# Row loads asked for behind the states, weight casts behind groups of projections, in a streaming hybrid encoder layer

## The diff under test

SyncE now stores the `z_sc` rows of the strip before ahead of asking for the rows two strips ahead, and asks for those only once the states of strip s are through TensorE (`s_mm`). GpSimd no longer issues casts between the norms of the next strip and between the residual rows; for each of strips 4 to 7 it issues six, each when one more group of the next strip's projections has been written, and two after the residual rows. The bodies of the transfers, their number and their sizes are the same.

```diff
@@ SyncE
                 for s in range(NPREV, NSTRIP):
                     if s > NPREV + 1:
                         store_hT(s - 2)
+                    if s > NPREV:
+                        store_z1(s - 1)
                     if s + 2 < NSTRIP:
+                        sp.wait_ge(s_mm, s + 1)
                         for m in range(TILES[s + 2]):
                             load_x(4 * (s + 2) + m)
-                    if s > NPREV:
-                        store_z1(s - 1)
                     load_xr(s)
@@ GpSimd, ln0_apply
                         pl.tensor_scalar(out=xb[:, m, :], in0=x_tile(t)[0][:], scalar1=rstd0[:, t:t + 1],
                                          scalar2=nmr0[:, t:t + 1], op0=ALU.mult, op1=ALU.add).then_inc(ln0_ap, 1)
-                        if s >= 5:
-                            for k in range(m, 4, TILES[s]):
-                                cast(2 * row0(s - 1) + k)
@@ GpSimd, residual
                         pl.tensor_tensor(out=xr[r % 4][:], in0=xr[r % 4][:], in1=G0a[:], op=ALU.mult).then_inc(xr_g, 1)
-                        cast(2 * row0(s) + 4 + m)
@@ GpSimd, loop over strips
                     if s > NPREV:
                         ln1(s - 1)
+                    if s < SAMP:
+                        for k, n in enumerate((0, 1, 2, 3, 8, 9) if s == NPREV else (4, 5, 6, 7, 8, 9)):
+                            wait_acc_written(pl, ("proj", s + 1, n))
+                            cast(8 * (s - NPREV) + k)
                     residual(s)
+                    if s < SAMP:
+                        cast(8 * (s - NPREV) + 6)
+                        cast(8 * (s - NPREV) + 7)
                     if s + 2 < NSTRIP:
                         ln0(s + 2)
```

## What the kernel has to compute

```
xp = layer_norm(x_prompt);  xs = layer_norm(x_sample)          # rows of 1024
q, k, v, u = split(x @ w_in)                                   # 512 | 128 | 128 | 512
a = sink_attention(q, k, v) over a window of own chunk + 2 chunks of 64
s, new_state = s5_mixer(u, h0, ...)     # complex diagonal scan over positions, GELU, GLU
mix = concat(a, s) @ w_out
h = layer_norm(DN_ALPHA * x + mix)
g, up = split(h @ w_gate_up)                                   # 1024 x 5632
y = layer_norm(DN_ALPHA * h + (silu(g) * up) @ w_down)
```

## Where the time went without the edit

| | |
|---|---|
| time, median of 3 runs | 1136.03 us (1133.97 to 1244.65) |
| profiled execution, its own time | 1137.81 us |
| span of its slowest core | 1136.3 us (core 0) |
| spans of the 8 cores | 1117.8 to 1136.3 us |
| busy share: PE, DVE, ACT, POOL | 83%, 47%, 33%, 24% |
| mean granted TensorE clock | 0.909 to 0.920 |

### Its profile

One profiled execution on the slowest core, in us unless ns is written; L12 is line 12 of the kernel. 1 busy time (PEld: TensorE's weight loads), 2 busy tenths in 40 slices (PEclk: granted clock), 3 DMA queues, 4 the chain that ended last, 5 costly groups with the idle time before them and its releaser, 6 DMA issues.

```text
span 1136.3 us, 22643 instructions; the slowest of 8 cores (1117.8 to 1136.3 us)
## 1 busy us (share of the span) xinstructions
PE 940.1 (83%) x8708; PEld 530.0 (47%) x8708; DVE 534.4 (47%) x930; ACT 373.1 (33%) x561; POOL 276.0 (24%) x225
## 2 busy tenths in 40 slices
PE   1588776889887887876359699989999989999987
PEld 1255454435444445444125355435565534656533
DVE  6999763766745646453202123343223344213245
ACT  5555533445464463443211122112113111113110
POOL 2178050350620510602001103222003132002142
PEclk9888676998996997985669999999999999999999
DMA  8930259174446446341279977214646313654011
GB/s 209 238 90 17 60 91 204 27 117 148 88 73 168 89 54 194 56 149 42 81 197 188 192 158 165 68 46 112 173 107 147 76 58 99 159 128 96 19 57 74
DMA packets 175977, 128.24 MB, mean 113 GB/s; under 512 B 144960, under 2 KB 156992, under 8 KB 175360
## 3 DMA queue, kind: packets, MB, share of 16 engines
q1 hardware_dynamic: 166352, 103.95, 33.3%
q0 software_dynamic: 9520, 22.84, 14.6%
HBM read 125.54 MB, written 35.86 MB: 142 GB/s over the span
## 4 chain that ended last, share of the span: by engine, by line
PE 37%; DMA 5%; SPq 3%; DVE 2%; issue 1%; POOL 1%; ACT 1%; DVEq 0%; POOLq 0%; ACTq 0%
PE d_gb L1730 25%; PE d_gb L1742 12%; DMA d_wgu<-wgu_nat 3%; DMA d_r1q<-z_sc 1%; SPq L1662 1%; DMA d_B<-gbc 1%; SPq L1669 1%; DVE d_z L1793 1%; POOL d_yo L1878 1%; SPq L1677 1%; DVE d_stats L1796 0%; DVE d_yo L1824 0%; ACT d_z L1772 0%; ACT d_r1q L1751 0%; POOL d_rstd L1872 0%
## 5 line engine op out<-in xcount | busy, mean ns | idle before, releaser
L1730 PE MATMUL d_gb<-d_hT,d_wgu 128*128 128x512 bf16 (+1 forms) x2112 | 350.5, 328 | 34.3 <-DMA d_wgu<-wgu_nat 20.1
L1730 PEld LDWEIGHTS d_gb<-d_hT,d_wgu 128*128 128x128 bf16 x2112 | 207.1, 98 | 177.8 <-issue 43.4
L1832 DVE TENSOR_TENSOR d_actT<-d_gb,d_sgq 128x512 bf16<-128x512 f32 (+1 forms) x132 | 73.4, 558 | 288.6 <-PE d_gb L1730 244.0
L1742 PE MATMUL d_gb<-d_wdn,d_actT 128*128 128x512 bf16 x792 | 177.0, 387 | 10.1 <-DVE d_z L1793 10.1
L1764 ACT ACTIVATE d_sgq<-d_gb 128x512 bf16<-128x512 f32 (+1 forms) x132 | 64.4, 490 | 260.7 <-PE d_gb L1730 252.4
L1742 PEld LDWEIGHTS d_gb<-d_wdn,d_actT 128*128 128x128 bf16 x792 | 78.5, 99 | 107.5 <-issue 18.3
L1863 POOL TENSOR_TENSOR d_r1q<-d_r1q,d_B 128x1024 f32<-128x1024 f32 x18 | 42.2, 2346 | 232.4 <-DVE d_r1q L1784 232.4
L516 PE MATMUL ACC<-tT,w_inb 128*128 128x512 bf16 (+1 forms) x288 | 73.5, 414 | 15.0 <-DMA w_inb<-w_in 5.5
L498 PE MATMUL TP<-identb,xb 128*128 128x128 bf16 x416 | 38.2, 250 | 50.7 <-ACT xb L802 35.0
L708 PE MATMUL ACC<-w_outb,catT 128*128 128x512 bf16 x288 | 69.9, 386 | 9.6 <-DVE Atok L1365 5.1
L1772 ACT ACTIVATE d_z<-d_z,d_nmr,d_rstd 128x1024 f32<-128x1024 f32 x17 | 21.1, 1241 | 148.0 <-DVE d_nmr L1805 148.0
(11 more groups left out here) (190 smaller groups left out, 1197.7 us busy)
## 6 DMA issues: line engine op xcount, KB each, us to landing
d_wgu<-wgu_nat SPq DMA_DIRECT2D x132, 256.0 KB, 4.4
wgu_nat<-w_gate_up POOLq DMA_DIRECT2D x32, 352.0 KB, 5.4
z_sc<-xr SPq DMA_DIRECT2D x18, 512.0 KB, 12.6
d_r1q<-z_sc SPq DMA_DIRECT2D x18, 512.0 KB, 5.5
xt<-xprev SPq DMA_DIRECT2D x16, 512.0 KB, 16.0
xt<-xmain SPq DMA_DIRECT2D x16, 512.0 KB, 6.5
xr<-xmain SPq DMA_DIRECT2D x16, 512.0 KB, 5.4
y_main<-d_yo SPq DMA_DIRECT2D x16, 512.0 KB, 2.7
```

The lines of the kernel that those rows point to most:

```text
L1730: ins = pe.matmul(gu_bank(u, g)[:, 0:cn], lhsT=wgu[b][:, kt, g * 128:(g + 1) * 128], rhs=hT[p % 2][:, kt, c0:c0 + cn], start=kt == 0, stop ...
L1742: ins = pe.matmul(gq[6 + h][:], lhsT=actT[:, j, n * 128:(n + 1) * 128], rhs=wdn[:, j, h * 512:(h + 1) * 512], start=j == 0, stop=j == NJ - 1)
L1832: dv.tensor_tensor(out=actT[:, j, c0:c0 + cn], in0=gu_bank(u, 1)[:, 0:cn], in1=sgq[u % 2][:, 0:cn], op=ALU.mult).then_inc(am, 1)
```

## On the chip

The kernel now needs 2.0% more time.

| | before | after |
|---|---|---|
| time, median (range) | 1135.0 us (1133.27 to 1244.65, 4 runs) | 1157.14 us (1152.07 to 1161.74, 4 runs) |
| ratio to before, 95% interval | 1 | 1.0199 [1.0137, 1.0262] |
| profiled execution, its own time | 1137.81 us | 1161.74 us |
| spans of the 8 cores | 1117.8 to 1136.3 us | 1130.7 to 1160.2 us |
| median of the 8 spans | 1125.7 us | 1143.1 us |

The kernel became about 2% slower, clear of the noise. A run of any of these kernels can fall into a second, slower state of the chip, as the one of 1244.65 us did; every median time given here is over all runs, and the ratios compare the runs outside that state.

What follows compares the result with a forecast made beforehand. TensorE was taken to set the first stage's pace, losing time to instructions late behind DMA backlog. From 1136 us, 9 us came off for waits in the states and 3 us went back for the scan's output: 1130 us, range 1119 to 1140.

Steps and rivals of the forecast that it cites:

- No wait of it ends on the row loads or the casts themselves.: First stage, 200 to 560 us: TensorE, busy 280.5 of 360 us, never waits directly for row loads or casts.
- I take off 3 us: Scan's output behind the states, some 290 short matmuls: part of the wait can return there, costing 3 us.
- The strongest rival: Denser traffic behind the states starves the scan's output in three or four strips, 5 us each: 1143 us; no separate chance.
- I expect most of the 11.7 us gone: States on core 0: with 14 us of transfers moved out ahead of them, about 9 us of TensorE's waits go.
- unchanged as forecast: Feed-forward stage: the change was claimed to leave it as it was, with no term in the sum.
- The later row loads and residual rows have slack.: Row loads and residual rows, now later, cost nothing; the residual is first added at 399 us.
- The waits on issue.: States of strip 6: TensorE's stops of 5.30 and 1.77 us read as its own instructions arriving late behind the DMA backlog.

## Review

### Why the prediction was wrong

The forecast was 1130 us in 1119 to 1140, a small gain; the kernel took 1157.14 us, 22 us more than before. The direction was wrong, and the price of the moved traffic was the step that failed. The forecast put it at 3 us in the scan's output and at nothing for the small stores beside it; together they came to some 30 us in the median core.

**The main cause.** Six casts of `w_gate_up` for each strip, moved behind groups of the next strip's projections, fill the DMA engines just where TensorE needs two small things from them. In strip 7 four 32 KB stores of the sample's keys and values land 18.3 to 19.0 us after their issue, behind the casts and four residual tiles; their one buffer `kvo` keeps ScalarE, and behind it TensorE, waiting for 19.7 us (3.2 before). In strips 5 and 6 the scan's output, 288 mostly short matmuls in each, stands still on issue (it waits for nothing that the profile names) for 14.6 us in sum on core 0 (1.0 before). From the written states to the scan's last output the three strips took 8.5, 7.5 and 14.5 us longer in the median core: 30.5 us. With the casts' part of the change alone the kernel took 1153.91 us, ratio 1.0142 [1.0064, 1.0221], and showed both waits (18.2 and 14.0 us); with the row loads and stores alone it took 1137.04 us, ratio 1.0014 [0.9975, 1.0054]. With the casts issued behind the residual rows, and buffers of their own for the two key/value tiles, both waits all but vanish (3.2 us on issue, none for the buffer) and the kernel takes 1130.47 us, ratio 0.9952 [0.9919, 0.9986].

**"No wait of it ends on the row loads or the casts themselves."** True of the profile before, and too narrow. The traffic was judged by the transfers that the diff names, not by all that share the engines with it. The profile before showed ScalarE waiting 3.9 us and TensorE 3.2 us for a store of `kvo`: a wait on a DMA, on TensorE's path, in the very stretch into which the traffic was moved. It is a fixed chain (store, buffer, copy, PSUM bank, TensorE), so its landing time enters in full. For the four stores of the first tile, the time to landing went from about 2 us (1.9 to 2.4) to over 18 (18.3 to 19.0), and no row of the sum held it. Giving the two tiles separate buffers alone took the ratio from 1.0199 to 1.0061 [1.0015, 1.0107], about 16 us of the 22 (8 us on the cores at the usual clock, see below). In the traces of core 0, 7 us of the 19.7 came back as issue waits, since TensorE then reached the full DMA engines sooner.

**"I take off 3 us" for the scan's output.** The mechanism was named and its size was wrong: 14.6 us on core 0 in strips 5 and 6, and 21.3 us in strips 5 to 7 once the `kvo` wait no longer hid the third. The sum itself held the warning. It put 16 us of casts and up to 12 us of row loads between 358 and 385 us, 28 us of work for engines that have 27; the DMA engines of core 0 were then 92% busy there. And before, a stretch with DMA at 84% had cost the states 7.07 us in one strip. The strongest rival, 5 us in each of three or four strips and 1143 us, described this part well, but its time lay outside the range.

**"I expect most of the 11.7 us gone", in the states.** Right: 1.7 us stayed on core 0, and attention with states in strip 6 fell from 43.5 to 37.5 us in the median core. It gives back 6 us there and 1 us in strip 7. The part ahead of strip 5 is another 5.5 us shorter; the row loads alone and the casts alone each show 3.3 to 4 of it. Some 3 us of that are the same waits in the states of strip 4 (4.5 us before and 1.6 after in the median core), which the forecast had not counted; the rest was not pursued. Sum for the median core: 30.5 less 12.5 is 18 us. The feed-forward stage begins 18 us later, is itself unchanged as forecast, and the measured spans differ by 17.4.

**"The later row loads and residual rows have slack."** Right: the row loads alone left the kernel's time as it was (over the cores at the usual clock they took 5 us off the median span, which only in part is the 4 us ahead of strip 5). The gain expected in the states did not come from them either. With the casts alone moved, attention and states of strip 6 fell to 36 us; with the row loads alone they stayed at 42.5.

**The waits on issue.** The forecast read them as TensorE's own instructions arriving late behind the backlog. The traces bear that out: each of the 226 such waits of more than 1 us in the six kernels ended 0.7 to 1.6 us behind a packet of the queue called `instruction`. The waits also follow the backlog: they left the states when it left (DMA 3% busy, 1.7 us), came to the scan's output with it (95%, 15.9 us), and all but left again when the casts came later (3.2 us). When such a packet was asked for, no trace shows. The Trainium skill ("Runtime: NRT & Kernel Launch", section "Instruction fetch mechanics") says that a sequencer fetches its next block of instructions, 16 KiB, by a DMA queue of its own, and calls the cost mostly hidden. The trace agrees with the first, by the packets of 16 KB; that the cost is mostly hidden it does not bear out, with single waits of 5.30 and 7.18 us. The Trainium skill's "DMA: Bandwidth & Descriptors", section "Issuing engines are not separate DMA queues", says that DMAs started by different engines run on the same 16 DMA engines and interleave. The trace agrees: with the casts on GpSimd's queue moved and nothing else, the first tile's stores on SyncE's queue landed 16.8 to 17.6 us after their issue in place of 1.9 to 2.4.

**What a lower clock adds.** The waits are not all of the 22 us, and the forecast had no term for the rest. In each of the four runs of the changed kernel, two neighbouring cores or more ran at a lower granted clock (mean 0.88 to 0.89), and the slowest core was one of them. The other cores have a median span of 1139.2 us, against 1128.0 us over 16 runs of the kernel before: 11 us more. In the profiled execution, cores 0, 1, 6 and 7 kept their clock and began the feed-forward stage at 577 us, 12.5 us later than the median core before. Cores 2 to 5 began it 24 to 32.5 us later than they had before. So roughly half of the 22 us is the waits, net of what the states gave back, and the other half comes with the lower clock. The waits alone would still have refuted the forecast: with the casts alone moved, and no core granted less than 0.900, the kernel took 1147.73 and 1148.54 us.

### What to carry to other kernels

Before traffic is moved, list everything in the new place that waits for any DMA, however small: stores that free a single buffer, and long runs of short matmuls that stop on issue when the DMA engines are full. A 3 us wait on a small store is the sign of a chain that can grow with the queue in front of it (to 19.7 us here); a second buffer removed it. Judge the new place by the sum of DMA work against its length: by the estimate above, 28 us of transfers in 27 us of time, and it starved what stood there. The same casts issued some 30 us later in each strip, behind the scan's output, gave a gain together with the second buffer. And where the slowest cores of a run are a pair at a lower clock, compare the other cores too, before a mechanism is made to carry the whole difference.

### What the runs showed of the hardware

Between 200 and 540 us on core 0 before, 32 packets of 16 KB came by the queue called `instruction` (`q8`). TensorE stood still until the next of them was in, for up to 7.18 us on core 0 where six casts stood in the DMA engines.

In the changed kernel's profiled execution cores 2 to 5 ran at a granted clock of 0.81 for 131 to 146 us in sum, between 271 and 439 us. That is between the two levels of 1.2 and 2.4 GHz (0.50 and 1.00). Core 0 had 1.00 there. Busy time from 310 to 350 us, core 5 and then core 0 of the changed kernel:

```profile
310.00:350.00 40.00, 36.41 (x226) 15.38 (x225) 17.39 (x45) 22.61 (x36) 10.12 (x10) 0.81 0.28 85
```
```profile
310.00:350.00 40.00, 34.71 (x367) 18.20 (x369) 21.39 (x58) 25.06 (x40) 10.96 (x12) 1.00 0.31 98
```

Eight matmuls of 512 columns took 2.27 us there against 1.89 us. In each of the four runs of the changed kernel at least one pair of neighbouring cores (4 and 5, or 6 and 7) had a mean clock of 0.88 to 0.89. Whether the change brings it on stays open. A pair below 0.895 is in all four runs of the changed kernel; of the runs behind the ratios it is in seven of nine with the row loads alone, in four of seven with the casts behind the residual rows, in three of seven with the `kvo` buffers, in one of three with the casts alone, and in none of 16 of the kernel before. It is not bound to the change, since two other runs of the kernel before had it (1158.45 us with cores 4 and 5 at 0.884, 1155.35 us with cores 6 and 7 at 0.883 and 0.886). What it costs shows with the row loads alone: cores 4 and 5 had 0.888 and 0.889 and spans of 1137.0 and 1140.4 us, the other six 1115.9 to 1124.6. The Trainium skill ("TensorE: Matmul & The Clock Gate", section "Seeing it yourself") tells of a peak-current limiter that takes a whole die to 13/16 of the clock, 0.81, when three of its cores run dense matmuls. The level agrees with the trace; the extent does not, since here two cores of each die had it and the other two had not. What chooses the pair stays open. It makes the slowest core a worse measure of a mechanism than the median of the eight.
